# Indexer and attention keys projected in three even column groups instead of two full ones and a narrow one

## The chip, the cores and the metric

The kernel runs on all 8 cores of one Trainium2 chip, as the same program on different data. The metric is the device time of the slowest core in microseconds (us), from several executions.

## The reference, cut to what matters

One layer of a streaming encoder. Each core computes 128 of the 1024 prompt frames and one sample stream of 16 new frames; it projects keys for all 1024 prompt frames and the 16 new ones, so 1040 columns. The parts at the change are the indexer keys (`ik`) and the attention keys (`ak`):

```
a = rms_norm(x, g_pre_mix)
proj = a @ w_in
rq, rk, rv, rg, aq, ak, av, iq, ik, iw = jnp.split(proj, SPLIT_OFFSETS, axis=-1)
...
idx = jax.nn.relu(jnp.einsum('bqhd,bsd->bqhs', qi, ki).astype(jnp.float32) * (IDX_DIM ** -0.5))
score = jnp.einsum('bqhs,bqh->bqs', idx, w.astype(jnp.float32) * (IDX_HEADS ** -0.5))
...
sel_score, sel = lax.top_k(score, n_sel)
...
logits = jnp.einsum('bqgrd,bqkgd->bqgrk', qg, k_sel).astype(jnp.float32) * (HD ** -0.5)
```

Then follow softmax, the retention heads, the output projection and an MLP of 4096 units. The key outputs are those of the core's own 128 frames and of the 16 new ones.

## The kernel before, in words

**Number format.** Values of the projections are split in a high and a low part (`xx`, `w`). A product is three matmuls, high by high, high by low, low by high (`three`, lines 1198 to 1202), so that a projection over 8 chunks of 128 features is 24 matmuls (`columns`, line 1204). Weights come in blocks of 128 columns; ScalarE makes each high part (`split_hi`, line 421), VectorE or GpSimd the low part (`split_lo`, line 425).

**Order.** Each engine has its own hand-written queue; semaphores join them. x comes in nine tiles: eight of 128 frames, one of 16.

- For each tile GpSimd multiplies by the gain (line 710), ScalarE squares it and makes the high part (lines 516, 520), VectorE sums the squares and makes the low part (lines 804, 807). Between tiles 6 and 7 GpSimd writes the low part of block 1, the value weights (line 716).
- TensorE sums squares (line 1285) and, after tile 3, computes the indexer keys of columns 0 to 511 (line 1292). From the fifth tile on, it computes the value rows of one tile each (`value_rows`, line 1269), which need the low part of block 1; with the last two go the small indexer weights.
- Then follow indexer keys 512 to 1023 (line 1299) and the 16 new ones (line 1301), the spread of the row scale over partitions (line 1266), four indexer query projections (line 1312, rows 1222 to 1226), and the attention keys in the same three column groups (line 1317, into banks 0 to 2).
- Then TensorE waits for the keys' and queries' low parts (lines 1320 to 1324) and computes the indexer scores (line 1329), which ScalarE clips (line 606) and VectorE adds up (lines 974, 978).
- Next come attention queries, one gate, and 18 retention key and value units (line 1382 on) with state updates (line 1374), beside which VectorE and ScalarE select the 256 highest scores in 44 steps. Attention, output projection and MLP follow.

**Keys on VectorE and ScalarE.** `keys` (line 938) runs for the indexer and, behind the scores, for the attention: per group VectorE scales the projection into `keys_raw` (line 943), ScalarE copies the high part (`keys_high`, line 583), VectorE subtracts for the low part (line 945). At the end the 16 new keys are scaled alone (line 950). ScalarE then issues two stores (lines 588, 589). The second call waits ahead of its second group for the stores of the first call (`k_out`, line 942), since both use the same `keys_raw`. GpSimd splits weights whenever ScalarE has made a high part, in these stages too (`split_plan`, line 80).

**Who waits for what.** The value rows wait for GpSimd's low part. The attention keys wait for the row scale (`scale_kept`). The scores wait for `k_lo` and `q_lo`. The state updates wait for VectorE's and GpSimd's rotated keys.

Of the kernel before, what the change touches and what calls it, by code (L numbers as in the profile page):

```python
# [7 lines left out]
ACT = mybir.ActivationFunctionType  # L8
F32 = mybir.dt.float32
# [8 lines left out]
P = 128  # L18
D = 1024
DC = D // P  # L20
SEQ, NEW, PAST = 1024, 16, 256
PT = SEQ // P
OWN, SAMPLE, TILES = PT - 1, PT, PT + 1
TOK = SEQ + NEW
BEFORE = SEQ - P
MINE = P + NEW
# [152 lines left out]
def layer_kernel(nc, a, o):  # L179
# [5 lines left out]
    def place(name, shape, dt=F32, at=None):  # L185
        nonlocal top
        size = -(-int(np.prod(shape[1:])) * (2 if dt == BF16 else 4) // 32) * 32
        here, top = (top, top + size) if at is None else (at, max(top, at + size))
        return nc.alloc_sbuf_tensor_at(name, shape, dt, offset=here)
# [96 lines left out]
    carry = place("carry", [P, 2, PAIRS])  # L286
    kf = place("keys_raw", [P, 2, 512], at=top)
    st, s0 = place("state", [P, PAIRS, HD], at=top - 4 * 1024), place("s0", [P, PAIRS, HD], at=top - 3 * 1024)
# [5 lines left out]
    with ExitStack() as ctx:  # L294
# [12 lines left out]
        tokens = lambda t: slice(P * t, P * t + rows_of(t))  # L307
        groups = [slice(0, 512), slice(512, SEQ), slice(SEQ, TOK)]
        iq_bank, aq_bank, gate_bank = (3, 4, 5, 6), (4, 5, 6, 3), (4, 4, 7, 2)
        score_bank = lambda j: bank[3 + j % 4]  # L310
# [194 lines left out]
        def _(act):  # L505
# [74 lines left out]
            def keys_high(n, first):  # L580
                for g in range(2):
                    act.wait_ge(k_raw, first + g + 1)
                    nc.scalar.activation(kT[0][:, groups[g]], kf[:, g], ACT.Copy).then_inc(k_hi, 1)
                    split((n, g))
                    select((n, g))
                act.wait_ge(k_new, first // 2 + 1)
                rows, own, new, dst = (slice(0, HD), "ki_p", "ki_s", kiS) if n == "ik" else (slice(0, P), "k_p", "k_s", kS)
                act.dma_start(o[own], kf[rows, 1, 512 - P:512]).then_inc(k_out, 16)
                act.dma_start(o[new], dst[rows, PAST:LS]).then_inc(k_out, 16)
# [12 lines left out]
            for j in range(16):  # L602
# [4 lines left out]
                split(("ix", j))  # L607
            keys_high("ak", 2)
            for m in range(PAIRS):
# [183 lines left out]
        def _(dve):  # L793
# [144 lines left out]
            def keys(n, first, banks, new):  # L938
                for g in range(2):
                    dve.wait_ge(k_done, 3 * (first // 2) + g + 1)  # L940
                    if g == 1 and first:
                        dve.wait_ge(k_out, 32)
                    nc.vector.tensor_tensor(kf[:, g], banks[g], rs[:, groups[g]], ALU.mult).then_inc(k_raw, 1)
                    dve.wait_ge(k_hi, first + g + 1)
                    nc.vector.tensor_tensor(kT[1][:, groups[g]], kf[:, g], kT[0][:, groups[g]].bitcast(F32),
                                            ALU.subtract).then_inc(k_lo, 1)
                    split((n, g))
                    select((n, g))
                dve.wait_ge(k_done, 3 * (first // 2) + 3)
                nc.vector.tensor_tensor(new[:, PAST:LS], banks[2][:, 0:NEW], rs[:, groups[2]], ALU.mult).then_inc(k_new, 1)  # L950

            dve.wait_ge(scale_kept, 3)
            keys("ik", 0, (bank[5], bank[6], bank[7][:, P:MINE]), kiS)
            def queries_low(m, n, new):
# [36 lines left out]
            dve.wait_ge(added, 16)  # L991
            keys("ak", 2, bank[0:3], kS)

# [203 lines left out]
        def _(pe):  # L1197
# [85 lines left out]
            for k in range(TILES):  # L1283
                pe.wait_ge(x_summed, k + 1)
                nc.tensor.matmul(bank[7][0:rows_of(k), 32 + k:33 + k], rs[:, tokens(k)], ones[:, 0:1], start=True,
                                 stop=True).then_inc(ssq, 1)
                if k == 0:
                    pe.wait_ge(early_in, EARLY)
                    nc.tensor.matmul(bank[4][0:HEADS, 0:TOEP], rbias[:], onehot[:], start=True, stop=True).then_inc(toep_mm, 1)
                if k == 3:  # L1290
                    pe.wait_ge(x_lo, 4)
                    columns(bank[5], IK, groups[0]).then_inc(k_done, 1)
                if k >= 4:
                    value_rows(k - 4)
# [3 lines left out]

            columns(bank[6], IK, groups[1]).then_inc(k_done, 1)
            pe.wait_ge(scaled, 2)  # L1300
            columns(bank[7][:, P:MINE], IK, groups[2]).then_inc(k_done, 1)
            pe.wait_ge(v_kept, TILES)
# [13 lines left out]
            for g in range(3):  # L1316
                columns(bank[g][:, 0:rows_of(SAMPLE) if g == 2 else 512], AK, groups[g]).then_inc(k_done, 1)


            pe.wait_ge(k_new, 1)  # L1320
            pe.wait_ge(k_lo, 2)
            pe.wait_ge(iw_kept, 2)
# [37 lines left out]
            def state(i):  # L1360
# [7 lines left out]
                if i == OWN:  # L1368
                    pe.wait_ge(k_lo, 4)
                for j in range(4):  # L1370
# [7 lines left out]

            pe.wait_ge(k_raw, 4)
            pe.wait_ge(k_new, 2)  # L1380
# [290 lines left out]
```

## Time and profile before

| | us |
|---|---|
| runs | 486.49, 488.10, 508.99 |
| median of the runs | 488.10 |
| profiled execution, its own time | 486.45 |
| span of its slowest core (core 6) | 484.6 |
| spans of its cores | 477.8 to 484.6 |

The span goes from the first to the last instruction of a core; the profiled execution's time is 1.85 us above the longest span. In a timeline a row has a start (us from the span's start), a duration, the engine, the line, what is written and read, and how many instructions are merged; brackets hold the idle time ahead of it and what ended it. Matmul rows overlap, so that the time per matmul is read from start to start. The granted clock is a share of 2.4 GHz.

### The profile page before, as it was taken

To read this page: it belongs to the slowest core of one execution; us is meant where nothing else is said; L and a number is where in the kernel's file an instruction comes from. 1 tells how busy PE (TensorE), PEld (TensorE's weight loads), DVE (VectorE), ACT (ScalarE), POOL (GpSimd) and SP (SyncE) were. 2 spreads that over 40 slices of the span, in tenths; PEclk is the share of its full clock that TensorE was granted. 3 is DMA by queue.
4 is the path that set the end of the run, shared out by engine and by line. 5 is a ranking of instruction groups with operands and counts; after the bars stand their busy time and mean duration, and the time that the engine had idled before them with its cause. 6 is when DMAs were issued, how large, how long until landed. Compare 5 with 4: busy or idle time off the path is not lost.

```text
span 484.6 us, 7489 instructions; the slowest of 8 cores (477.8 to 484.6 us)
## 1 busy us (share of the span) xinstructions
PE 431.7 (89%) x2903; PEld 365.6 (75%) x2903; DVE 223.9 (46%) x564; ACT 159.0 (33%) x272; POOL 124.2 (26%) x102
## 2 busy tenths in 40 slices
PE   0299999849889999989988999998799999999993
PEld 0179898529667757767556666798799999999992
DVE  3892356496877767787785225411411111000003
ACT  2662324443465556546611125620311111000000
POOL 3594123532523223424572150000400000000002
PEclk9999879959989999999997557999799999999996
DMA  7772434231401001011126993039567888820001
GB/s 208 203 196 94 126 120 144 81 130 49 158 28 45 1 2 43 6 40 43 45 88 199 270 345 133 1 128 323 193 219 266 263 270 278 266 98 0 1 1 49
DMA packets 23306, 62.44 MB, mean 129 GB/s; under 512 B 4824, under 2 KB 9064, under 8 KB 23272
## 3 DMA queue, kind: packets, MB, share of 16 engines
q1 hardware_dynamic: 21232, 60.37, 38.9%
q10 hardware_dynamic: 2040, 1.60, 1.3%
q8 instruction: 23, 0.38, 0.3%
q14 instruction: 11, 0.09, 0.1%
HBM read 60.72 MB, written 1.24 MB: 128 GB/s over the span
## 4 chain that ended last, share of the span: by engine, by line
issue 38%; DVE 7%; PE 5%; POOL 3%; ACT 2%; DVEq 0%; POOLq 0%; ACTq 0%
DVE way L912 2%; ACT junk L577 1%; PE wide L1236 1%; DVE rank L916 1%; POOL near L762 1%; POOL r_ret L718 1%; POOL r_columns L718 1%; ACT w_hi_lo L421 1%; DVE rot_b L1019 1%; PE wide L1461 1%; PE wide L1463 1%; DVE mask_s L1042 0%; PE wide L1432 0%; PE wide L1266 0%; PE wide L1439 0%
## 5 line engine op out<-in xcount | busy, mean ns | idle before, releaser
L425 POOL TENSOR_TENSOR w_hi_lo<-w_raw_early,w_hi_lo 128x1024 fp32r<-128x1024 f32 x22 | 55.3, 2520 | 54.2 <-ACT w_hi_lo L421 54.2
L1200 PE MATMUL wide<-w_hi_lo,x_hi_lo 128*128 128x512 f32 (+1 forms) x160 | 65.3, 408 | 0.0
L1201 PE MATMUL wide<-w_hi_lo,x_hi_lo 128*128 128x512 f32 (+1 forms) x160 | 63.9, 399 | 0.0
L1202 PE MATMUL wide<-w_hi_lo,x_hi_lo 128*128 128x512 f32 (+1 forms) x160 | 63.8, 399 | 0.0
L1236 PE MATMUL wide<-h_gained,w_raw_mid 128*128 128x144 f32 x384 | 50.5, 295 | 2.9 <-ACT h_gained L685 2.9
L1236 PEld LDWEIGHTS wide<-h_gained,w_raw_mid 128*128 128x128 f32 x384 | 49.5, 197 | 3.4 <-issue 2.5
L718 POOL TENSOR_TENSOR r_columns<-mean_squares,minus_half 128x1 f32<-128x1 f32 (+1 forms) x6 | 3.2, 548 | 182.7 <-DVE mean_squares L1152 182.7
L577 ACT ACTIVATE junk<-score,key 128x1024 bf16<-128x1024 f32 x32 | 36.7, 1147 | 30.2 <-DVE key L864 28.7
L1236 PE MATMUL wide<-f,w_raw_mid 128*128 128x144 f32 x304 | 38.6, 288 | 0.0
L1236 PEld LDWEIGHTS wide<-f,w_raw_mid 128*128 128x128 f32 x304 | 37.6, 190 | 0.1
L1200 PEld LDWEIGHTS wide<-w_hi_lo,x_hi_lo 128*128 128x128 f32 (+1 forms) x160 | 28.3, 177 | 9.6
L1202 PEld LDWEIGHTS wide<-w_hi_lo,x_hi_lo 128*128 128x128 f32 (+1 forms) x160 | 28.2, 176 | 9.5
L1201 PEld LDWEIGHTS wide<-w_hi_lo,x_hi_lo 128*128 128x128 f32 (+1 forms) x160 | 28.2, 176 | 8.3
L1223 PE MATMUL wide<-x_hi_lo,w_hi_lo 128*128 128x288 f32 x96 | 28.4, 377 | 5.5 <-ACT relued L606 3.3
L1185 DVE TENSOR_SCALAR y<-wide,gains 128x144 f32<-128x144 f32 x8 | 2.9, 367 | 62.7 <-ACT sq_y L697 62.7
L1178 DVE SCALAR_TENSOR_TENSOR f_root<-wide,r_pre 128x288 f32<-128x288 f32 x16 | 7.3, 457 | 49.8 <-PE wide L1236 49.8
L741 POOL TENSOR_TENSOR rot_tmp<-rot_a,rot_b 128x256 f32<-128x256 f32 (+1 forms) x18 | 13.3, 737 | 60.3 <-DVE rot_b L1019 60.0
L421 ACT ACTIVATE w_hi_lo<-w_raw_early 128x1024 fp32r<-128x1024 f32 x27 | 27.8, 1045 | 0.0
L1223 PEld LDWEIGHTS wide<-x_hi_lo,w_hi_lo 128*128 128x128 f32 x96 | 20.2, 216 | 7.6 <-ACT relued L606 4.0
L694 ACT ACTIVATE f<-f_root 128x288 f32<-128x288 f32 x16 | 7.1, 443 | 56.6 <-DVE f_root L1178 56.6
L697 ACT ACTIVATE sq_y<-wide 128x144 f32<-128x144 f32 x8 | 2.3, 290 | 62.4 <-PE wide L1236 62.4
L1222 PE MATMUL wide<-x_hi_lo,w_hi_lo 128*128 128x144 f32 x84 | 21.5, 256 | 0.0
(273 smaller groups left out, 860.1 us busy)
## 6 DMA issues: line engine op xcount, KB each, us to landing
w_raw_mid<-in_w_blocks SPq DMA_DIRECT2D x48, 512.0 KB, 5.8
w_raw_early<-in_w_blocks SPq DMA_DIRECT2D x36, 512.0 KB, 3.6
w_raw_late<-in_w_blocks SPq DMA_DIRECT2D x15, 512.0 KB, 5.2
x_in<-in_x_p SPq DMA_DIRECT2D x7, 512.0 KB, 5.4
near<-toeplitz_scratch SPq DMA_DIRECT2D x8, 128.0 KB, 4.9
x_own<-in_x_p SPq DMA_DIRECT2D x1, 512.0 KB, 6.7
barred<-in_barred SPq DMA_DIRECT2D x1, 512.0 KB, 5.0
ramp<-in_ramp ACTq DMA_DIRECT2D x1, 512.0 KB, 3.9
```

The lines of the kernel that those rows point to most:

```text
L421: nc.scalar.activation(w[0][:, b % RING], raw(b), ACT.Copy).then_inc(w_hi, 1)
L425: kind.tensor_tensor(w[1][:, b % RING], raw(b), w[0][:, b % RING].bitcast(F32), ALU.subtract).then_inc(w_lo[by_pool(b)], 1)
L577: nc.scalar.activation(junk[:], score[:], ACT.Sign, scale=-1.0, bias=limit, accum_out=c_sum[:, 1:2]).then_inc(sl_act, 1)
L718: power = lambda out, v: nc.gpsimd.tensor_tensor(out, v, minus_half[0:v.shape[0]].broadcast_to(list(v.shape)), ALU.pow)
L741: nc.gpsimd.tensor_tensor(dst[0:n], ra[0:n, i % 2], rb[0:n, i % 2], ALU.add).then_inc(r_rot, 1)
L912: nc.vector.tensor_tensor(way[:], c_sum[:], goal[:, 0, :], ALU.is_ge).then_inc(sl_way, 1)
L1200: nc.tensor.matmul(out, lhs[0], rhs[0], start=first, stop=False)
L1201: nc.tensor.matmul(out, lhs[0], rhs[1], start=False, stop=False)
L1202: return nc.tensor.matmul(out, lhs[1], rhs[0], start=False, stop=last)
L1222: nc.tensor.matmul(out[:, 0:n], lo, parts[:, 0, c], start=False, stop=False)
L1223: mm = nc.tensor.matmul(out[:, 0:2 * n].rearrange("p (k n) -> p k n", k=2), hi, parts[:, :, c], start=starts, stop=stops)
L1236: mm = nc.tensor.matmul(out, raw(b)[:, P * c:P * (c + 1)], src[:, c], start=first and c == 0, stop=last and c == DC - 1)
```

## The change

`key_groups` replaces the groups of 512, 512 and 16 columns by 352, 352 and 336 in both key projections; the last one holds 320 prompt columns and the 16 new ones. The first needs three tiles of x and is issued one step earlier (behind the sum of squares of tile 2 and not 3). `keys` and `keys_high` loop over three groups; the 16 new keys are scaled within the third. `keys_raw` keeps its size and place. The counts that others wait for go from 2 to 3 and from 4 to 6, and the wait for the stores moves to the third group. The groups used for the scores stay.

```diff
...
     cos, sin2 = place("cos", [P, TILES, HALF]), place("sin2", [P, TILES, HD])
     kdec, qdec = place("kdec", [P, TILES, HEADS]), place("qdec", [P, HEADS])
     carry = place("carry", [P, 2, PAIRS])
-    kf = place("keys_raw", [P, 2, 512], at=top)
+    kf = place("keys_raw", [P, SEQ], at=top)
     st, s0 = place("state", [P, PAIRS, HD], at=top - 4 * 1024), place("s0", [P, PAIRS, HD], at=top - 3 * 1024)
     onehot = nc.alloc_sbuf_tensor_at("onehot", [BUCKETS, TOEP], F32, offset=top - 2 * 1024)
     gT = place("gate", [P, PAIRS, MINE], at=top - 2 * 1024)
...
         rows_of = lambda t: NEW if t == SAMPLE else P
         tokens = lambda t: slice(P * t, P * t + rows_of(t))
         groups = [slice(0, 512), slice(512, SEQ), slice(SEQ, TOK)]
+        key_groups = [slice(0, 352), slice(352, 704), slice(704, TOK)]
         iq_bank, aq_bank, gate_bank = (3, 4, 5, 6), (4, 5, 6, 3), (4, 4, 7, 2)
         score_bank = lambda j: bank[3 + j % 4]
 
...
                                          accum_out=c_sum[:, 1:2]).then_inc(sl_act, 1)
 
             def keys_high(n, first):
-                for g in range(2):
+                for g in range(3):
+                    cells = slice(key_groups[g].start, min(key_groups[g].stop, SEQ))
                     act.wait_ge(k_raw, first + g + 1)
-                    nc.scalar.activation(kT[0][:, groups[g]], kf[:, g], ACT.Copy).then_inc(k_hi, 1)
+                    nc.scalar.activation(kT[0][:, cells], kf[:, cells], ACT.Copy).then_inc(k_hi, 1)
                     split((n, g))
                     select((n, g))
-                act.wait_ge(k_new, first // 2 + 1)
+                act.wait_ge(k_new, first // 3 + 1)
                 rows, own, new, dst = (slice(0, HD), "ki_p", "ki_s", kiS) if n == "ik" else (slice(0, P), "k_p", "k_s", kS)
-                act.dma_start(o[own], kf[rows, 1, 512 - P:512]).then_inc(k_out, 16)
+                act.dma_start(o[own], kf[rows, BEFORE:SEQ]).then_inc(k_out, 16)
                 act.dma_start(o[new], dst[rows, PAST:LS]).then_inc(k_out, 16)
 
 
...
                     act.wait_ge(added, j - 3)
                 nc.scalar.activation(rl[:, j % 4], score_bank(j), ACT.Relu, scale=float(HD ** -0.5)).then_inc(relued, 1)
                 split(("ix", j))
-            keys_high("ak", 2)
+            keys_high("ak", 3)
             for m in range(PAIRS):
                 act.wait_ge(q_raw, PAIRS + 2 * m + 2)
                 nc.scalar.activation(qT[0][:, m], aqf[:, m, 0:P], ACT.Copy).then_inc(q_hi, 1)
...
                 nc.vector.tensor_copy(cells, bank[g][:, 0:cells.shape[1]]).then_inc(scale_kept, 1)
 
             def keys(n, first, banks, new):
-                for g in range(2):
-                    dve.wait_ge(k_done, 3 * (first // 2) + g + 1)
-                    if g == 1 and first:
+                for g in range(3):
+                    cells = slice(key_groups[g].start, min(key_groups[g].stop, SEQ))
+                    n_cells = cells.stop - cells.start
+                    dve.wait_ge(k_done, first + g + 1)
+                    if g == 2 and first:
                         dve.wait_ge(k_out, 32)
-                    nc.vector.tensor_tensor(kf[:, g], banks[g], rs[:, groups[g]], ALU.mult).then_inc(k_raw, 1)
+                    nc.vector.tensor_tensor(kf[:, cells], banks[g][:, 0:n_cells], rs[:, cells], ALU.mult).then_inc(k_raw, 1)
+                    if g == 2:
+                        nc.vector.tensor_tensor(new[:, PAST:LS], banks[2][:, n_cells:n_cells + NEW], rs[:, groups[2]],
+                                                ALU.mult).then_inc(k_new, 1)
                     dve.wait_ge(k_hi, first + g + 1)
-                    nc.vector.tensor_tensor(kT[1][:, groups[g]], kf[:, g], kT[0][:, groups[g]].bitcast(F32),
+                    nc.vector.tensor_tensor(kT[1][:, cells], kf[:, cells], kT[0][:, cells].bitcast(F32),
                                             ALU.subtract).then_inc(k_lo, 1)
                     split((n, g))
                     select((n, g))
-                dve.wait_ge(k_done, 3 * (first // 2) + 3)
-                nc.vector.tensor_tensor(new[:, PAST:LS], banks[2][:, 0:NEW], rs[:, groups[2]], ALU.mult).then_inc(k_new, 1)
 
             dve.wait_ge(scale_kept, 3)
-            keys("ik", 0, (bank[5], bank[6], bank[7][:, P:MINE]), kiS)
+            keys("ik", 0, (bank[5], bank[6], bank[7][:, P:512]), kiS)
             def queries_low(m, n, new):
                 dve.wait_ge(q_hi, n + 1)
                 nc.vector.tensor_tensor(qT[1][:, m], aqf[:, m, 0:P], qT[0][:, m].bitcast(F32), ALU.subtract).then_inc(q_lo, 1)
...
             nc.vector.tensor_copy(score_s[:], bank[7][0:NEW, 128:128 + LS]).then_inc(s_copied, 1)
             dve.wait_ge(s_copied, 1)
             dve.wait_ge(added, 16)
-            keys("ak", 2, bank[0:3], kS)
+            keys("ak", 3, bank[0:3], kS)
 
             for m in range(PAIRS):
                 dve.wait_ge(q_done, PAIRS + m + 1)
...
                 if k == 0:
                     pe.wait_ge(early_in, EARLY)
                     nc.tensor.matmul(bank[4][0:HEADS, 0:TOEP], rbias[:], onehot[:], start=True, stop=True).then_inc(toep_mm, 1)
-                if k == 3:
-                    pe.wait_ge(x_lo, 4)
-                    columns(bank[5], IK, groups[0]).then_inc(k_done, 1)
+                if k == 2:
+                    pe.wait_ge(x_lo, 3)
+                    columns(bank[5][:, 0:352], IK, key_groups[0]).then_inc(k_done, 1)
                 if k >= 4:
                     value_rows(k - 4)
             for t in range(TILES - 4, TILES):
                 value_rows(t)
 
 
-            columns(bank[6], IK, groups[1]).then_inc(k_done, 1)
+            columns(bank[6][:, 0:352], IK, key_groups[1]).then_inc(k_done, 1)
             pe.wait_ge(scaled, 2)
-            columns(bank[7][:, P:MINE], IK, groups[2]).then_inc(k_done, 1)
+            columns(bank[7][:, P:P + TOK - 704], IK, key_groups[2]).then_inc(k_done, 1)
             pe.wait_ge(v_kept, TILES)
             for t in range(TILES):
                 n = rows_of(t)
...
 
             pe.wait_ge(scale_kept, 3)
             for g in range(3):
-                columns(bank[g][:, 0:rows_of(SAMPLE) if g == 2 else 512], AK, groups[g]).then_inc(k_done, 1)
+                columns(bank[g][:, 0:key_groups[g].stop - key_groups[g].start], AK, key_groups[g]).then_inc(k_done, 1)
 
 
             pe.wait_ge(k_new, 1)
-            pe.wait_ge(k_lo, 2)
+            pe.wait_ge(k_lo, 3)
             pe.wait_ge(iw_kept, 2)
             pe.wait_ge(q_lo, PAIRS)
             pe.wait_ge(q_new, PAIRS)
...
                 if i == 0:
                     pe.wait_ge(k_new, 2)
                 if i == OWN:
-                    pe.wait_ge(k_lo, 4)
+                    pe.wait_ge(k_lo, 6)
                 for j in range(4):
                     p, r = 2 * half + j // 2, head_rows[j % 2]
                     v = vc[0:n, t % 2, HD * j:HD * (j + 1)] if t < OWN else \
...
                 mm.then_inc(st_done, 1)
 
 
-            pe.wait_ge(k_raw, 4)
+            pe.wait_ge(k_raw, 6)
             pe.wait_ge(k_new, 2)
             for i in range(KV_UNITS):
                 half, t = divmod(i, TILES)
```

## Rows read from the trace of the kernel before

**Rows 1.** The page, busy time of each engine

```profile
PE 431.7 (89%) x2903; PEld 365.6 (75%) x2903; DVE 223.9 (46%) x564; ACT 159.0 (33%) x272; POOL 124.2 (26%) x102
```

**Rows 2.** The list of cores: span, mean granted TensorE clock

```profile
core 0: 482.0 us, clock 0.924
...
core 2: 482.5 us, clock 0.928
...
core 6: 484.6 us, clock 0.921
```

**Rows 3.** Timeline of core 0, TensorE: start, us, engine, line, what, count

```profile
62.63 0.80 PE L1266 MATMUL wide<-ident,row_scale_col 128*128 128x128 f32 x5
...
72.83 0.40 PE L1200 MATMUL wide<-x_hi_lo,w_hi_lo 128*128 128x512 f32 x1
...
86.64 0.50 PE L1329 MATMUL wide<-keys_hi,queries_hi 64*128 64x512 f32 x2
```

**Rows 4.** Timeline of core 6, TensorE, indexer keys to the first score

```profile
54.15 0.40 PE L1200 MATMUL wide<-x_hi_lo,w_hi_lo 128*128 128x512 f32 x1
...
59.73 0.17 PE L1200 MATMUL wide<-x_hi_lo,w_hi_lo 128*128 128x16 f32 x1
...
62.33 3.08 PE L1266 MATMUL wide<-ident,row_scale_col 128*128 128x128 f32 x18
...
75.62 0.40 PE L1200 MATMUL wide<-x_hi_lo,w_hi_lo 128*128 128x512 f32 x1
...
89.43 0.50 PE L1329 MATMUL wide<-keys_hi,queries_hi 64*128 64x512 f32 x2
```

**Rows 5.** Timeline of core 0, VectorE, last indexer query

```profile
84.22 0.17 DVE L957 COPY iq_s<-att_queries 128x16 f32<-128x16 f32 x1
```

**Rows 6.** Windows of core 6, TensorE: stretch, length, busy (count), granted clock, DMA

```profile
135.00:140.00 5.00, 5.00 (x16) 0.66 0.00 0
...
65.00:70.00 5.00, 5.00 (x22) 0.50 0.00 0
```

**Rows 7.** The same window of core 0

```profile
65.00:70.00 5.00, 5.00 (x42) 1.00 0.00 0
```

**Rows 8.** Timeline of core 6, TensorE, first key group and first value rows

```profile
24.76 0.79 PE L1200 MATMUL wide<-x_hi_lo,w_hi_lo 128*128 128x512 f32 x1 [0.76 <-DVE x_hi_lo L807]
...
33.33 0.38 PE L1248 MATMUL wide<-w_hi_lo,x_hi_lo 128*128 128x256 f32 x1 [0.45 <-POOL w_hi_lo L425]
...
33.72 0.34 PE L1248 MATMUL wide<-w_hi_lo,x_hi_lo 128*128 128x256 f32 x1
...
33.95 0.33 PE L1248 MATMUL wide<-w_hi_lo,x_hi_lo 128*128 128x256 f32 x1
```

**Rows 9.** Timeline of core 6, VectorE, low part of x tile 2

```profile
20.35 1.21 DVE L807 TENSOR_TENSOR x_hi_lo<-x_gain,x_hi_lo 128x1024 fp32r<-128x1024 f32 x1
```

**Rows 10.** Timeline of core 6, GpSimd, low part of the value weights

```profile
29.88 3.39 POOL L425 TENSOR_TENSOR w_hi_lo<-w_raw_early,w_hi_lo 128x1024 fp32r<-128x1024 f32 x1
```

**Rows 11.** Timeline of core 6, TensorE, first state update

```profile
134.57 0.45 PE L1374 MATMUL wide<-ret_values,k_decayed 128*64 128x64 f32 x8 [2.54 <-issue]
```

**Rows 12.** Timeline of core 6, TensorE, value rows at half clock

```profile
50.12 0.53 PE L1248 MATMUL wide<-w_hi_lo,x_hi_lo 128*128 128x256 f32 x1
...
50.55 0.52 PE L1248 MATMUL wide<-w_hi_lo,x_hi_lo 128*128 128x256 f32 x1
```

**Rows 13.** Timeline of core 6, VectorE, attention keys

```profile
112.84 0.69 DVE L943 TENSOR_TENSOR keys_raw<-wide,row_scale 128x512 f32<-128x512 f32 x1
...
114.23 0.69 DVE L945 TENSOR_TENSOR keys_lo<-keys_raw,keys_hi 128x512 fp32r<-128x512 f32 x1 [0.70 <-ACT keys_hi L583]
...
116.22 1.93 DVE L945 TENSOR_TENSOR keys_lo<-keys_raw,keys_hi 128x512 fp32r<-128x512 f32 x1 [0.70 <-ACT keys_hi L583]
...
118.17 0.44 DVE L996 TENSOR_REDUCE att_queries<-wide 128x144 f32<-128x288 f32 x1
```

**Rows 14.** Timeline of core 6, GpSimd, at the same time

```profile
115.23 2.39 POOL L425 TENSOR_TENSOR w_hi_lo<-w_raw_early,w_hi_lo 128x1024 fp32r<-128x1024 f32 x1 [10.27 <-ACT w_hi_lo L421]
```

## Prediction

> **What bounds the kernel now.** I read the page first, then the list of cores, then TensorE's timeline of the slowest core and of one of the quicker ones, then the windows with the granted clock, and last VectorE's and GpSimd's timelines at both places where keys are made. On the page TensorE is busy 89% of the span [rows 1], but a busy matmul row is no proof of a bound, so the cores are compared. They do the same work, and yet core 6 takes 484.6 us and core 0 takes 482.0 [rows 2]. Core 0 starts its first indexer score at 86.64 [rows 3] and core 6 at 89.43 [rows 4]: 2.8 us apart, and 2.6 us apart at the end. Whatever moves the start of the scores therefore moves the end almost one for one. Before that start TensorE is the engine that is late: VectorE has its last indexer query ready at 84.22 + 0.17 = 84.39 in core 0 [rows 5], 2.25 us before TensorE gets there.
>
> Why core 6 is late: from the scale spread to the attention keys it needs 75.62 - 62.33 = 13.29 us [rows 4], core 0 72.83 - 62.63 = 10.20 [rows 3]. In 65 to 70 us core 6 had a granted clock of 0.50, the 1.2 GHz level [rows 6], core 0 had 1.00, the 2.4 GHz level [rows 7]. In both cores the narrow group of 16 columns ran just ahead. So half clock costs core 6 3.1 us there.
>
> **The change part by part.** *Unit prices.* Each group is 24 matmuls (8 chunks by three terms). Warm, 512 columns take (59.73 - 54.15) / 24 = 0.2325 us, 16 columns (62.33 - 59.73) / 24 = 0.108 us [rows 4]: the narrow group costs almost half of a full one. 512 columns at 2.4 GHz are 0.213, so 0.019 is fixed. No row has 352 columns. Low bound, in proportion to 512: 0.160 (and 0.153 for 336). High bound, a straight line between the 16 and the 512 row: 0.192 and 0.188. I take columns plus 0.019, near the row of 512: 0.166 and 0.159.
>
> The Trainium skill ("TensorE: Matmul & The Clock Gate", section "Back-to-back issue gap") gives N / 2.4 + 2.5 ns for a warm matmul, 215.8 ns for 512; the row says 232.5, so the row decides. By the page the attention keys would gain 3.2 us and the late indexer groups 1.2. The same page ("Why this matters for your kernels") advises keeping all dimensions at 512 or more, which speaks against 352; if that made 352 as dear as the straight line above, the gain on the attention keys would vanish.
>
> *Attention keys.* Before 48 x 0.2325 + 24 x 0.108 = 13.75 (13.81 from 75.62 to 89.43 [rows 4]). After 24 x (0.166 + 0.166 + 0.159) = 11.78. Gain 1.97, bounds 2.4 and 0.0. VectorE's slack of 2.25 us in core 0 is just enough to let it through; the third indexer group takes about 0.25 of it, as ScalarE issues its two key stores later.
>
> *Indexer keys, the two groups behind the value rows.* Before 62.33 - 54.15 = 8.18 [rows 4]. After 24 x (0.166 + 0.159) = 7.80. Gain 0.38, bounds 0.7 and a loss of 0.9: here 160 columns come back that the first group gave up, and they eat most of the narrow group.
>
> *Indexer keys, the first group.* Now it waits for the low part of tile 3 and starts at 24.76 [rows 8]. After, it waits for tile 2, written from 20.35 for 1.21 us [rows 9]: start 21.6, and about 5.6 to 7.0 us long (its 8.1 us to 32.88, scaled by 352 / 512, to all 24 at 1.2 GHz), so it ends near 27.5 to 28.6. That gain is worth nothing: the next matmul, the first value row, starts at 33.33 when GpSimd has written the low part of the value weights [rows 8], 29.88 + 3.39 = 33.27 [rows 10], and nothing in GpSimd's queue ahead of that waits for the moved matmuls. The early part only turns 0.45 us of idle time [rows 8] into 5. And idle time has a price: after a wait of 2.54 us before 134.57 [rows 11] the clock averaged 0.66 in 135 to 140 [rows 6], which is 3.4 us at half clock. A value-row pair of 128 and 256 columns costs 33.95 - 33.72 = 0.23 at full [rows 8] and 50.55 - 50.12 = 0.43 at half clock [rows 12]. So 3.4 us at half clock lose 3.4 x (1 - 0.23 / 0.43) = 1.6 us. Bounds: 0 if the clock holds, 2.3 if half clock lasts the 5.0 us that it did in core 6 [rows 6].
>
> *Half clock behind the indexer keys.* The 16-column group is gone, and the groups that replace it keep the array dense right up to the spread. I take it that the stretch at half clock goes, in the cores that have it: 3.1 us in core 6, 0 in core 0. Bounds 0 and 3.1.
>
> *VectorE and ScalarE.* For the attention keys VectorE runs raw (112.84), waits for ScalarE, runs low (114.23) and repeats: with the second low part at 116.22, and the attention queries only at 118.17 [rows 13]. One group of 512 is 116.22 - 114.23 = 1.99 us in this serial loop. A group of 352 lies between 1.4 (in proportion) and 2.0; I take 1.55. Three take 4.65 against 4.0, so 0.6 is added, and TensorE's own gain doesn't cover it, because behind the scores VectorE is the late one: TensorE waits 2.54 us for the first state update [rows 11]. There is also the second low part, stretched to 1.93 us [rows 13] while GpSimd runs its weight split from 115.23 to 117.62 [rows 14]. It would still collide, and the third group now comes behind that collision instead of the 16-column copy: I take +0.9 in all. Bounds: -0.7 if the collision is missed (1.2 us less), +2.4 if one more split is met. The same loop for the indexer keys is hidden in VectorE's slack. The moved wait for the key stores, the wait counts of 3 and 6, and the stores themselves (two from ScalarE per call, as before) hold nothing late: nothing changes on SP's or GpSimd's queues.
>
> **The sum.** Core 0: +1.6 - 0.38 - 1.97 + 0.9 = +0.15. Core 6: the same less 3.1, -2.95. So the slow cores drop to where the quick ones are, and the quick ones stay. The slowest is then a core like core 2 (482.5 [rows 2]) plus 0.15 plus an unlucky half-clock stretch of up to 0.7 over the mean: about 483.0 against 484.6, 1.6 less. The profiled execution took 486.45, so 484.9 by its own count. The runs shown were 486.49, 488.10 and 508.99, median 488.1, which is 1.65 above the profiled one; a new set will lie between, and I add 0.6: **485.5 us**.
>
> **The rivals.** *A, dearer than before.* The place is the gap that the early first group leaves ahead of the value rows. If half clock lasts 5 us there (2.3) and the serial key loop meets another split (2.4), a core without an old half-clock stretch pays 4.7 and gains 2.35, +2.35: 482.5 + 2.35 is only 0.2 over today's slowest, but if the stretch behind the indexer keys also survives, because the spread and not the narrow group lets the clock fall, core 6 itself ends 2.35 later: 486.45 + 2.35 = 488.8. It decides from where gap and loop cost more than the 2.35 that the matmuls give. For it: the clock did fall behind a shorter wait [rows 6, 11]. Against it: core 0 ran the same spread at full clock [rows 7]. The skill's page on TensorE ("What's actually happening") says that "the default state is throttled, and activity releases the throttle", which is the side of this rival; the fall behind 2.54 us agrees.
>
> *B, a clearer gain.* The clock holds over the gap, or comes back at once, and the narrow matmuls were all that let it fall: 484.9 - 1.6 = 483.3 in the slowest core, and with 352 columns at their low bound (0.4 and 0.3 more) 482.6. For it: GpSimd's end is a fixed point, so nothing is lost there but the clock. Against it: the same rows as for A [rows 6, 11].
>
> *C, the change doesn't do what it says.* VectorE and not TensorE starts the scores once the keys are 2 us quicker, so that gain is lost and with it 1 to 2 us: 486.5, no change at all. For it: a slack of only 2.25 us in core 0. Against it: the slack still covers the 1.97.
>
> **How the numbers follow.** The forecast (half clock gone behind the keys, some paid at the value rows) 0.45, A 0.2, B 0.2, C 0.15. The likeliest gives 485.5, its own range 483.5 to 487.5. B reaches to 482, A to 488.8, and both shift by up to 1 us with the runs; 8 in 10 is 481.5 to 489.5. A measurement of this kernel can tell about 2%, 9.8 us. None of the cases reaches that: faster by more 0.03, within 0.94, slower by more 0.03 (a mechanism that I don't see).
>
> **What would show it.** Right: the first indexer group near 21.6 and the first value row still at 33.3, at a granted clock of 0.5; no half clock between the indexer keys and the attention keys in any core; attention keys to first score 11.8 us; attention queries about 6.2 us after the first raw attention keys instead of 5.3; cores closer together. Wrong: a first value row at another time than GpSimd's split, 352-column matmuls above 0.18 us, TensorE idle ahead of the first score, or a first state update that comes earlier after the first score than the 45.1 us that core 6 takes (134.57 - 89.43 [rows 4, 11]).

## The result and the profile after

The changed kernel took 493.71 us in its profiled execution, with a span of 491.9 us in its slowest core, core 2. The ratio to the kernel before is 1.0137, with an interval of 1.010 to 1.0174: 1.4% slower, where 485.5 us was forecast. (The median of its four runs, 504.26 us, includes two in which two cores of one die were disturbed; the ratio leaves such runs out.)

The list of cores, to be laid beside [rows 2]:

```profile
core 0: 488.1 us, clock 0.912
...
core 2: 491.9 us, clock 0.899
...
core 6: 487.7 us, clock 0.912
```

All eight cores end later than before (core 7 by 0.7 us, core 5 by 11.6), with a lower mean clock. The timeline of TensorE in core 6 answers to [rows 4, 8]:

```profile
21.61 0.66 PE L1205 MATMUL wide<-x_hi_lo,w_hi_lo 128*128 128x352 f32 x1 [0.55 <-DVE x_hi_lo L809]
...
27.51 0.50 PE L1290 MATMUL wide<-ones,row_scale 128*128 128x1 f32 x4
33.27 0.58 PE L1253 MATMUL wide<-w_hi_lo,x_hi_lo 128*128 128x256 f32 x1 [5.26 <-POOL w_hi_lo L426]
...
33.97 0.52 PE L1253 MATMUL wide<-w_hi_lo,x_hi_lo 128*128 128x256 f32 x1
...
34.40 0.52 PE L1253 MATMUL wide<-w_hi_lo,x_hi_lo 128*128 128x256 f32 x1
...
53.44 0.33 PE L1253 MATMUL wide<-w_hi_lo,x_hi_lo 128*128 128x256 f32 x1
...
53.66 0.33 PE L1253 MATMUL wide<-w_hi_lo,x_hi_lo 128*128 128x256 f32 x1
...
61.83 0.33 PE L1205 MATMUL wide<-x_hi_lo,w_hi_lo 128*128 128x352 f32 x1
...
69.38 2.27 PE L1271 MATMUL wide<-ident,row_scale_col 128*128 128x128 f32 x18
...
79.50 0.32 PE L1205 MATMUL wide<-x_hi_lo,w_hi_lo 128*128 128x352 f32 x1
...
91.01 0.50 PE L1334 MATMUL wide<-keys_hi,queries_hi 64*128 64x512 f32 x2
```

The early group, the idle time and GpSimd's end at 33.27 are where they were forecast. What follows is not: a pair of value rows costs 34.40 - 33.97 = 0.43 us and still does so when 20 us have gone by; only near 53 us it is 53.66 - 53.44 = 0.22. The value rows last 61.83 - 33.27 = 28.56 us, before 54.15 - 33.33 = 20.82 [rows 4, 8]. The windows of the same core (stretch, length, busy, granted clock, DMA share, GB/s) show the stretch, at 0.50, the 1.2 GHz level:

```profile
20.00:25.00 5.00, 3.97 (x13) 1.00 0.73 230
...
35.00:40.00 5.00, 5.00 (x26) 0.50 0.27 98
45.00:50.00 5.00, 5.00 (x24) 0.50 0.00 0
50.00:55.00 5.00, 5.00 (x32) 0.68 0.63 198
55.00:60.00 5.00, 5.00 (x46) 1.00 0.90 226
...
70.00:75.00 5.00, 5.00 (x42) 1.00 0.28 102
```

The indexer queries, which 65 to 70 us held before, with 0.50 in core 6 [rows 6], now stand in 70 to 75 us, at 1.00. VectorE's attention keys in core 6 answer to [rows 13]:

```profile
115.44 0.53 DVE L947 TENSOR_TENSOR keys_raw<-wide,row_scale 128x352 f32<-128x352 f32 x1
116.53 0.52 DVE L952 TENSOR_TENSOR keys_lo<-keys_raw,keys_hi 128x352 fp32r<-128x352 f32 x1 [0.56 <-ACT keys_hi L585]
...
118.05 2.23 DVE L952 TENSOR_TENSOR keys_lo<-keys_raw,keys_hi 128x352 fp32r<-128x352 f32 x1 [0.56 <-ACT keys_hi L585]
...
121.63 0.45 DVE L1001 TENSOR_REDUCE att_queries<-wide 128x144 f32<-128x288 f32 x1
```

121.63 - 115.44 = 6.19 us instead of 118.17 - 112.84 = 5.33. The second low part is again the stretched one, beside GpSimd's split, as in [rows 14].

Where the time went, as means over the eight cores, from the first row of each stage to the first of the next:

| stage | before | after | change |
|---|---|---|---|
| start of the value rows | 33.36 | 33.42 | +0.06 |
| value rows | 20.46 | 29.15 | +8.69 |
| late indexer key groups | 8.20 | 7.55 | -0.65 |
| spread and indexer queries | 11.55 | 10.12 | -1.43 |
| attention keys to the first score | 13.81 | 11.52 | -2.29 |
| first score to raw attention keys | 23.82 | 24.57 | +0.75 |
| raw attention keys to attention queries | 5.33 | 6.19 | +0.87 |
| span | 482.26 | 487.70 | +5.44 |

The stages add up to +6.00; the other -0.56 us comes behind them.

### The profile page after: what moved, and what is told of

The parts are those of the page before. It is cut to its first block, busy times and chain, and to the rows that moved or that the text cites. A ratio compares the mean times of both kernels' runs of the same rounds, so it can differ in the third digit from the quotient of the medians.

```text
span 491.9 us, 7495 instructions; the slowest of 8 cores (483.7 to 491.9 us)
## 1 busy us (share of the span) xinstructions
PE 436.1 (89%) x2903; PEld 373.8 (76%) x2903; DVE 226.0 (46%) x568; ACT 159.2 (32%) x274; POOL 123.5 (25%) x102
## 4 chain that ended last, share of the span: by engine, by line
issue 38%; DVE 7%; PE 5%; POOL 2%; ACT 2%; DVEq 0%; POOLq 0%; ACTq 0%
DVE way L914 1%; ACT junk L578 1%; PE wide L1241 1%; DVE rank L918 1%; POOL near L764 1%; POOL r_ret L720 1%; POOL r_columns L720 1%; ACT w_hi_lo L422 1%; DVE rot_b L1024 1%; PE wide L1466 1%; PE wide L1468 1%; DVE mask_s L1047 0%; PE wide L1271 0%; PE wide L1437 0%; PE wide L1444 0%
## 5 line engine op out<-in xcount | busy, mean ns | idle before, releaser
L578 ACT ACTIVATE junk<-score,key 128x1024 bf16<-128x1024 f32 x32 | 36.7, 1147 | 29.6 <-DVE key L866 28.1
L1207 PEld LDWEIGHTS wide<-w_hi_lo,x_hi_lo 128*128 128x128 f32 (+1 forms) x160 | 28.2, 176 | 9.6
L1205 PEld LDWEIGHTS wide<-w_hi_lo,x_hi_lo 128*128 128x128 f32 (+1 forms) x160 | 28.1, 176 | 9.6
L1206 PEld LDWEIGHTS wide<-w_hi_lo,x_hi_lo 128*128 128x128 f32 (+1 forms) x160 | 28.2, 176 | 8.3
L1228 PE MATMUL wide<-x_hi_lo,w_hi_lo 128*128 128x288 f32 x96 | 26.6, 358 | 6.3 <-ACT relued L608 3.3
L1253 PE MATMUL wide<-w_hi_lo,x_hi_lo 128*128 128x256 f32 (+1 forms) x72 | 26.5, 447 | 4.7 <-POOL w_hi_lo L426 4.7
L1228 PEld LDWEIGHTS wide<-x_hi_lo,w_hi_lo 128*128 128x128 f32 x96 | 18.8, 201 | 8.8 <-ACT relued L608 4.0
L1253 PEld LDWEIGHTS wide<-w_hi_lo,x_hi_lo 128*128 128x128 f32 (+1 forms) x72 | 19.0, 267 | 4.9 <-POOL w_hi_lo L426 4.8
```

Of the source, the lines that this page charges most:

```text
L578: nc.scalar.activation(junk[:], score[:], ACT.Sign, scale=-1.0, bias=limit, accum_out=c_sum[:, 1:2]).then_inc(sl_act, 1)
L1205: nc.tensor.matmul(out, lhs[0], rhs[0], start=first, stop=False)
L1206: nc.tensor.matmul(out, lhs[0], rhs[1], start=False, stop=False)
L1207: return nc.tensor.matmul(out, lhs[1], rhs[0], start=False, stop=last)
L1228: mm = nc.tensor.matmul(out[:, 0:2 * n].rearrange("p (k n) -> p k n", k=2), hi, parts[:, :, c], start=starts, stop=stops)
L1253: mm = nc.tensor.matmul(out.rearrange("p (k n) -> p k n", k=2), hi, parts[:, :, c], start=c == 0, stop=c == DC - 1)
```

## Experiments

The question of the first four kernels was whether the idle time ahead of the value rows did it, and what the other parts are worth. Ratios are to the kernel before, with their intervals; a kernel run once has its one time beside the median of the kernel before on the same chip.

**The first group issued late.** It goes right ahead of the first value row.

```diff
-                if k == 2:
+                if k == 4:
                     pe.wait_ge(x_lo, 3)
                     columns(bank[5][:, 0:352], IK, key_groups[0]).then_inc(k_done, 1)
```

> The changed kernel, but its first indexer group (352 columns) is issued right ahead of the first value row and not two steps earlier, so that TensorE goes into the value rows without a gap of 5.3 us. Theory (the gap drops the clock and the value rows can't bring it back): value rows to second indexer group 19.4 to 20.9 us instead of 28.6 to 29.8, first score near 82 to 84 us, slowest core near 481 to 483 us, 1 to 1.5% below the changed kernel at least. Rival 1 (value rows are slow because of the new group sizes or the third pass on VectorE): value rows stay at 28 us or more, time as the changed kernel. Rival 2 (half clock is a matter of time since the start): half clock stays.

0.9993 (0.9957 to 1.0029). TensorE in core 6:

```profile
32.61 0.32 PE L1207 MATMUL wide<-x_hi_lo,w_hi_lo 128*128 128x352 f32 x1
33.23 0.38 PE L1253 MATMUL wide<-w_hi_lo,x_hi_lo 128*128 128x256 f32 x1 [0.30 <-POOL w_hi_lo L426]
```

With 0.30 us of idle time in place of 5.26 the value rows take 19.46 to 22.24 us in the eight cores, and the first score comes at 81.9 to 86.1. Seven cores end at 475.6 to 481.9 us; core 0 ends at 487.3, later than the 481 to 483 expected of the slowest.

**The gap filled.** Unused matmuls stand between the early group and the value rows (`columns` takes the chunks as an argument for this).

```diff
                     columns(bank[5][:, 0:352], IK, key_groups[0]).then_inc(k_done, 1)
+                    columns(bank[6][:, 0:352], IK, key_groups[0])
+                    columns(bank[6][:, 0:176], IK, slice(0, 176), chunks=range(4))
```

> The changed kernel with idle TensorE time filled: behind the first indexer group the same 24 matmuls are repeated into a bank that is overwritten later, and 12 more of 176 columns, some 5 us of work that nothing uses. Theory (idle time drops the clock): value rows 19.4 to 20.9 us, first score near 82 to 84, as the kernel with the late first group. Rival 1 (group sizes or VectorE): value rows 28 us or more. Rival 2 (the order alone, an early first group, costs): no faster than the changed kernel.

0.9965 (0.9929 to 1.0001); value rows 19.5 to 21.8 us, first score 81.8 to 85.5. TensorE in core 6:

```profile
32.74 0.39 PE L1253 MATMUL wide<-w_hi_lo,x_hi_lo 128*128 128x256 f32 x1
...
33.13 0.33 PE L1253 MATMUL wide<-w_hi_lo,x_hi_lo 128*128 128x256 f32 x1
...
33.36 0.33 PE L1253 MATMUL wide<-w_hi_lo,x_hi_lo 128*128 128x256 f32 x1
```

More work on TensorE made the kernel 1.7% quicker than the changed one (0.9965 / 1.0137). That the idle time ahead of the value rows is the cause is shown from both sides: without it, by another order or by filling it, they are quick.

**Only the attention keys in three groups.** The indexer keys stay in groups of 512, 512 and 16; against the kernel before:

```diff
+        split_of = lambda first: key_groups if first else groups
...
-                for g in range(2):
+                for g in range(3 if first else 2):
...
```

> The kernel before with the three even groups for the attention keys alone; indexer keys stay 512, 512, 16. Theory: value rows as before, attention keys 11.5 instead of 13.8 us, first score 2.3 earlier, then 0.9 given back by the third group in VectorE's and ScalarE's key loop: 1 to 1.5 us below the kernel before, ratio 0.997. Rival (the key loop is the main cost of the change): as slow as the kernel before or slower, first score to first state update 2 us longer or more.

1.0032 (1.0003 to 1.0062): a miss. The attention keys did fall to 11.5 us (12.0 in core 3), but the key loop took 6.20, and in four cores (0, 4, 5 and 6) the indexer queries behind the 16-column group took 9.9 to 10.0 us instead of 7.92, as in three cores of the kernel before. These four and core 3 spent 58.8 to 58.9 us between the attention transposes and the output projection, where the kernel before has 52.2 to 56.2. Why these cores is open.

**Groups of 512, 264 and 264.** The first stands at its old place, so that no gap arises, and no narrow group is left.

```diff
-        key_groups = [slice(0, 352), slice(352, 704), slice(704, TOK)]
+        key_groups = [slice(0, 512), slice(512, 776), slice(776, TOK)]
...
-                if k == 2:
-                    pe.wait_ge(x_lo, 3)
+                if k == 3:
+                    pe.wait_ge(x_lo, 4)
...
```

> Three groups of 512, 264 and 264 columns in both key projections; the first one is issued at its old place, behind tile 3. Theory: the start is that of the kernel before (TensorE busy into the value rows), the two late indexer groups take 24 x 2 x 0.12 = 5.8 us instead of 8.2, attention keys 11.3 instead of 13.8, no half clock behind the indexer keys; first score near 81 to 83, 4 to 5 us below the kernel before in the slowest core, ratio 0.990. Rival (even groups are what counts): 264 columns cost as much as 288 beside 144 do at most, 0.175, and the gain shrinks to 1 us.

0.994 (0.9913 to 0.9967): quicker than both kernels, though by less than the 0.990 expected. Value rows 19.5 to 20.8 us, late indexer groups 5.8, attention keys 11.47, first score 79.7 to 82.6.

**Is it the 352 columns?** The kernel before, with its first group moved behind the value rows:

```diff
-                if k == 3:
-                    pe.wait_ge(x_lo, 4)
-                    columns(bank[5], IK, groups[0]).then_inc(k_done, 1)
...
             for t in range(TILES - 4, TILES):
                 value_rows(t)
+            columns(bank[5], IK, groups[0]).then_inc(k_done, 1)
```

> The kernel before with its first indexer group of 512 columns moved behind the value rows, so that nothing wide runs ahead of them; no 352-column group anywhere. My theory (the value rows can't bring the clock back by themselves within some 20 us, whatever the column groups are): TensorE idles from the sum of squares of tile 3 to about 33.3 us, value rows take 28 to 30 us in every core, the indexer keys 13.5 to 14 us, the first score comes at 97 to 102 us and the time is 496 to 503 us, 2.5 to 3.5% over the kernel before. Rival (it is the 352-column groups, or the way the value rows are issued after them, that are to blame): value rows 19 to 22 us with one short stretch at half clock, first score at 90 to 94 us, time 489 to 493 us.

499.52 us beside 486.46. TensorE in core 0:

```profile
34.23 0.58 PE L1248 MATMUL wide<-w_hi_lo,x_hi_lo 128*128 128x256 f32 x1 [6.08 <-POOL w_hi_lo L425]
...
34.93 0.52 PE L1248 MATMUL wide<-w_hi_lo,x_hi_lo 128*128 128x256 f32 x1
...
35.36 0.52 PE L1248 MATMUL wide<-w_hi_lo,x_hi_lo 128*128 128x256 f32 x1
```

Again 0.43 us a pair, and 28.5 to 29.8 us of value rows in all cores, with no group of 352 anywhere: the grouping is not to blame, the place of the early group is. The Trainium skill ("TensorE: Matmul & The Clock Gate", section "What's actually happening") says that the throttled state is the default; these pairs, slow from the first one, agree.

**A shorter gap.** The changed kernel, with its first group of 352 one step later, where the 512 used to be.

```diff
-                if k == 2:
+                if k == 3:
```

> The changed kernel with its first group of 352 columns one step later, behind the sum of squares of tile 3, so that it starts near 24.8 us, ends near 30 and leaves about 3 us idle instead of 5.3. If any gap of a few microseconds drops the clock and the value rows then keep it down: value rows 28 to 30 us, first score 90 to 92.5 us, time like the changed kernel (1.01 to 1.015 of the kernel before). If it takes the longer gap: value rows 19.5 to 22 us, first score 81.5 to 85.5, time 0.993 to 1.0 of the kernel before. I lean to the first, 6 to 4.

493.41 us beside 486.46; value rows 27.2 to 29.6 us. TensorE in core 0:

```profile
29.50 0.28 PE L1290 MATMUL wide<-ones,row_scale 128*128 128x1 f32 x2
33.63 0.39 PE L1253 MATMUL wide<-w_hi_lo,x_hi_lo 128*128 128x256 f32 x1 [3.85 <-POOL w_hi_lo L426]
...
34.03 0.52 PE L1253 MATMUL wide<-w_hi_lo,x_hi_lo 128*128 128x256 f32 x1
...
34.46 0.52 PE L1253 MATMUL wide<-w_hi_lo,x_hi_lo 128*128 128x256 f32 x1
```

A gap of 3.0 to 3.85 us, by core, costs as much as one of 5.26. In core 0 the first row is still a quick one (0.39 us against 0.58 in the changed kernel): here and in five other cores the clock falls 0.4 to 1.9 us after the value rows begin, in cores 5 and 6 some 1.2 us ahead of them. Moving the group one step back mends nothing.

**Real work in the gap.** The second group of 352 (a wide group, as those of 512) goes ahead of the first value row.

```diff
+                if k == 4:
+                    pe.wait_ge(x_lo, 6)
+                    columns(bank[6][:, 0:352], IK, key_groups[1]).then_inc(k_done, 1)
                 if k >= 4:
                     value_rows(k - 4)
...
-            columns(bank[6][:, 0:352], IK, key_groups[1]).then_inc(k_done, 1)
```

> The changed kernel with its second group of 352 columns issued right before the first value row (it waits for tile 5's low part, ready near 31 us), so that wide real work stands between the gap and the value rows. My theory (wide matmuls bring the clock back, the value rows don't): that group runs at half clock for some 3 to 5 us and the value rows then take 19.5 to 22 us; the first value row is at 35 to 40 us (GpSimd's low part no longer sets it), the late indexer keys take 3.8 us, first score at 83 to 87 us, time 0.993 to 1.003 of the kernel before. Rival (the gap alone decides, and once the clock is down all value rows are slow): value rows 27 to 30 us, first score over 90 us, time 1.01 or more.

483.61 us beside 486.46. TensorE in core 0:

```profile
31.03 0.66 PE L1205 MATMUL wide<-x_hi_lo,w_hi_lo 128*128 128x352 f32 x1 [2.27 <-DVE x_hi_lo L809]
...
36.52 0.28 PE L1253 MATMUL wide<-w_hi_lo,x_hi_lo 128*128 128x256 f32 x1
...
36.81 0.33 PE L1253 MATMUL wide<-w_hi_lo,x_hi_lo 128*128 128x256 f32 x1
...
37.04 0.33 PE L1253 MATMUL wide<-w_hi_lo,x_hi_lo 128*128 128x256 f32 x1
```

A gap of 2.27 us stays, and the group behind it begins at half clock (24 matmuls in 5.49 us, where the late groups need 3.86), but the value rows start at 0.23 us a pair and take 19.35 us in seven cores (22.07 in core 2). In the eight cores the gap is 2.2 to 3.7 us; in two of them, 1 and 7, with 2.9 and 3.1, the clock does not fall at all, so the length of the gap alone doesn't decide. The first score comes at 80.9 to 85.0, earlier than expected.

**Why 20 us?** Up to here a wide group brings the clock back in a few microseconds and the first value rows don't. That value rows can do it shows in the kernel before. Six of its cores fall to half clock near 50 us [rows 12], with no gap ahead and 8 us or more behind the last sum of squares, and are back some 3 us later, in value rows alone. Core 6:

```profile
50.00:55.00 5.00, 5.00 (x46) 0.66 0.65 185
```

What lets the clock fall there is open. Between the first value rows stands something that neither the wide group nor the later value rows have: the one-column sums of squares of tiles 4 to 8 (line 1290), one ahead of each of the first five tiles. In all 24 cores of the changed kernel and of the two kernels with 28 us the quick pairs begin in the sixth tile or at the start of the seventh, the first ones without such a matmul ahead. Two kernels change that alone. The first takes the sums of tiles 5 to 8 together, behind five tiles of value rows:

```diff
             for k in range(TILES):
+                if k == 5:
+                    for t in range(1, 5):
+                        value_rows(t)
                 pe.wait_ge(x_summed, k + 1)
...
-                if k >= 4:
-                    value_rows(k - 4)
+                if k == 4:
+                    value_rows(0)
```

> The changed kernel with the one-column sums of squares of tiles 5 to 8 moved from between the first value rows to behind the fifth, so that five tiles of value rows run without one; the idle gap ahead of the first value row stays. So far the clock came back only 4 to 8 us after the last sum of squares, near 53 to 56 us. Theory (a sum of squares between two tiles of value rows keeps the clock from coming back): it comes back while the first two or three tiles of value rows run, at 37 to 42 us; value rows 21 to 25 us instead of 28.5 to 29.8, first score at 83 to 88 us, time 0.995 to 1.006 of the kernel before. Rival (the value rows can't bring it back, or it takes some 20 us whatever lies between): value rows 28 to 30 us, first score 90 to 93 us, time 1.01 to 1.017.

1.0028 (0.9996 to 1.0061). The gap is still there, but core 6 has its clock back at 40 us, ahead of the sums at 45.6 (timeline of its value rows, then windows):

```profile
33.01 0.58 PE L1253 MATMUL wide<-w_hi_lo,x_hi_lo 128*128 128x256 f32 x1 [4.90 <-POOL w_hi_lo L426]
...
39.26 0.52 PE L1253 MATMUL wide<-w_hi_lo,x_hi_lo 128*128 128x256 f32 x1
...
40.34 0.33 PE L1253 MATMUL wide<-w_hi_lo,x_hi_lo 128*128 128x256 f32 x1
```

```profile
35.00:40.00 5.00, 5.00 (x25) 0.50 0.13 52
40.00:45.00 5.00, 5.00 (x45) 0.99 0.01 3
```

In the eight cores the quick pairs begin at 38.4 to 40.4 us, and the value rows take 22.6 to 23.8. The second kernel puts an unused one-column matmul ahead of each of the last four tiles too:

```diff
             for t in range(TILES - 4, TILES):
+                nc.tensor.matmul(bank[6][0:P, 400:401], rs[:, tokens(0)], ones[:, 0:1], start=True, stop=True)
                 value_rows(t)
```

> The changed kernel with one unused one-column matmul more ahead of each of the last four tiles of value rows, so that such a matmul stands ahead of all nine (the result goes to an unused column). Theory (a one-column matmul between two tiles keeps the clock from coming back): half clock through to the second indexer key group, value rows 33 to 36.5 us (19.46 us at full clock times 0.43 / 0.23 for all of it), first score at 95 to 99 us, time 498 to 502 us. Rival (the clock comes back some 20 us after the first value row in any case): value rows 28.5 to 30 us, first score 90 to 93 us, time 492 to 495 us.

504.05 us beside 487.02. The windows of core 6:

```profile
50.00:55.00 5.00, 5.00 (x25) 0.50 0.64 214
60.00:65.00 5.00, 5.00 (x25) 0.50 0.06 24
70.00:75.00 5.00, 5.00 (x36) 1.00 0.00 0
```

Half clock through the value rows, 36.7 to 37.1 us of them, and the clock back only at their very end or with the second key group. Stage, first score (99.3 to 101.7) and time are all a little over what was expected. Four tiny matmuls cost 8 us of value rows. With both directions tried, the sums of squares are shown to keep the clock down. What about them does it (their one column, or the loading of their weights) wasn't tried.

**The serial key loop.** In the version of 512, 264 and 264, the split of block 15 moved behind the third attention key group.

```diff
-            ("ix", 6): [13], ("ix", 10): [14], ("ak", 0): [15], ("aq", 0): [16], ("aq", 1): [17], ("aq", 3): [18],
+            ("ix", 6): [13], ("ix", 10): [14], ("ak", 2): [15], ("aq", 0): [16], ("aq", 1): [17], ("aq", 3): [18],
...
```

> The version with groups of 512, 264 and 264 columns, with the weight split of block 15 moved from behind the first attention key group to behind the third. If GpSimd's split is what stretches a VectorE key operation there: from the first raw attention keys to the first attention query 6.2 becomes about 5.0 us, the time falls by some 1.2 us against that version, to 0.990 to 0.993 of the kernel before. Rival (the serial loop of VectorE and ScalarE sets it, or the first retention unit then waits for block 15): 6.2 us stays or the first state update comes later by what was won, 0.993 to 0.996.

0.9926 (0.9901 to 0.9951), no clear difference from the 0.994 without the move. VectorE in core 0, without it and with it:

```profile
109.50 2.14 DVE L952 TENSOR_TENSOR keys_lo<-keys_raw,keys_hi 128x264 fp32r<-128x264 f32 x1 [0.49 <-ACT keys_hi L585]
```

```profile
107.73 0.43 DVE L952 TENSOR_TENSOR keys_lo<-keys_raw,keys_hi 128x264 fp32r<-128x264 f32 x1 [0.49 <-ACT keys_hi L585]
...
110.47 2.03 DVE L961 TENSOR_TENSOR queries_lo<-att_queries,queries_hi 128x128 fp32r<-128x128 f32 x1 [0.38 <-ACT queries_hi L613]
112.42 2.37 DVE L962 COPY aq_s<-att_queries 128x16 f32<-128x16 f32 x1
```

The split was what stretched the key operation: 2.14 became 0.43, and the loop 4.49 us instead of 6.20. But the collision only moved: in core 0 three operations are stretched to 2.0 to 2.4 us in either version, one of them among the keys without the move and all three among the attention queries with it. From the attention queries to the first state update it is 17.95 us instead of 16.24, exactly what was won. That is the rival's mechanism, though its 0.993 to 0.996 and the 0.9926 can't be told apart from the theory's range by time alone. The Trainium skill ("SBUF — State Buffer", section "Who interferes with whom") has it that of the two engines the one that issues later waits; a copy of 16 columns at 2.37 us, with 0.17 when alone [rows 5], agrees.

## Why the prediction was wrong

**The step that failed** is the price of half clock behind the gap, "3.4 us at half clock", 1.6 us, with 2.3 as its upper bound. Place and sign were right: the clock did fall. The conversion was right too: 20 us times 1 - 0.23 / 0.43 are 9.3, on a stage of 19.46 at full clock 28.8, and 29.15 was the mean. With 8.69 in place of 1.6 the forecast's own sum gives 492.6 us. The duration was wrong by a factor of six. It was taken from [rows 6, 11], where half clock ended soon, in stretches with other work; I asked how long the clock stays down, and not what runs meanwhile. Here one-column matmuls stand between the tiles, and they hold it: about 20 us, 37 with four more of them, 4 to 7 with none.

**The other terms** came close, in the means of the table. The first group gains nothing and its end near 27.5 is as forecast. The late indexer groups gave 0.65 (0.38 forecast, bound 0.7) and the attention keys 2.29 (1.97, bound 2.4): 352 columns cost 79.66 - 79.50 = 0.16 us, in proportion to 512, not columns plus a fixed part. The half clock behind the narrow group is gone, 3.2 us in core 6 and 0.1 in core 0 (3.1 and 0). Its cause is borne out in part: no core of the nine kernels without a narrow group ahead of the spread falls there, four of eight do in the kernel before and in the one with only the attention keys changed, and none does in the kernel without an early group, which keeps the narrow one; so it isn't enough by itself. The key loop cost 0.87 (0.9). Not seen at all: 0.75 more from the first score to the raw attention keys. TensorE now comes to the scores 0.6 to 0.9 us behind VectorE's last query, and GpSimd's split of block 11 runs into the first score operations; that this is the reason is argued and wasn't tried. The kernel with only the attention keys changed agrees: in its four cores where TensorE comes 2.3 to 3.2 us behind, the stage takes 24.06 us, in the others, with 0.2 to 0.4, 24.8 to 25.1.

**The slowest core** adds to it. Core 2 spent 58.84 us between the attention transposes and the output projection, core 7 only 51.17, both in the same execution. Windows of core 2, then of core 7:

```profile
290.00:300.00 10.00, 9.96 (x43) 0.50 0.91 314
300.00:310.00 10.00, 8.84 (x66) 0.63 0.01 4
```

```profile
290.00:300.00 10.00, 8.79 (x54) 0.77 0.99 342
300.00:310.00 10.00, 9.14 (x111) 1.00 0.04 16
```

This stage differs by 7.7 us between the two, as core 2 stays at half clock longer, and they are the slowest and the quickest core; the 0.7 us that the forecast kept for such luck was too little. What sets it is open.

**The rivals.** A had the right place and the right side, but its price, 2.3 us for the gap, was as small as the forecast's own; its 488.8 is 4.9 short. B's condition (the clock comes back at once) is false. C is false too: VectorE didn't set the start of the scores, but only 0.6 to 0.9 us were missing. In the kernel with only the attention keys changed, three cores are down to 0.2 us, so that VectorE does set it there.

## What to carry to other kernels

The idle time itself cost nothing here, as the value rows started when they had before; but on TensorE ask what runs behind the gap: tiny matmuls strewn between narrow ones kept the clock down for 20 us here, while a wide group put into the gap brought it back in 3 to 4 us, and value rows with the tiny ones gathered into one place in 4 to 7. The Trainium skill ("TensorE: Matmul & The Clock Gate", section "Loop structure matters more than you think") has it that whether matmuls stay warm "is determined by your loop nest", and sets a nest with a long wait ahead of every matmul against one without; the value rows behind the gap (28.6 to 29.8 us) and behind the filled gap (19.5 to 21.8) agree. A price for half clock is a duration times a rate; take the duration only from a stretch with the same mix of work, or else let the range hold the whole stage.

## What was not expected of the hardware

- The sums of squares hold a low clock down, but don't bring a high one down: the value rows of the gap-filled kernel, with the same sums between them, start at full clock and take 19.5 to 21.8 us. Where they take over 19.5, the clock falls near 50 us, 8 us or more behind the last sum.
- The granted clock can read 1.00 while TensorE runs at half speed. In 20 to 25 us of the changed kernel it is 1.00, with the matmuls of 352 columns 0.29 us apart and not 0.16; in the kernel without an early group it reads 1.00 over the slow value rows. Windows of its core 0:

```profile
35.00:40.00 5.00, 5.00 (x25) 1.00 0.29 105
40.00:45.00 5.00, 5.00 (x25) 1.00 0.00 0
```

  25 rows in 5 us; the changed kernel has 24 to 26 at 0.50. The distance from start to start tells the speed there.
